# Attention in a decoder trunk: a group's scores ahead of the values' product of the four heads before it

## The edit

The values' product of four heads no longer stands at the end of its step. It is issued in the next step, behind the scores of that step's group (where there is one) and ahead of that step's transposes. Its own waits and matmuls are the same.

```diff
@@ -93,8 +93,6 @@
             for a, b, n, items in queue:
                 while items and (n - len(items)) * (b - a) < (st + 1 - a) * n:
                     yield items.pop(0)
-            if PV_LAG <= st < NS + PV_LAG and (st - PV_LAG) % PV_HEADS == PV_HEADS - 1:
-                yield ("pv", st)
 
     def merge(n):
         for mp in range(KD // 2):
@@ -1960,8 +1958,6 @@
                     mm.then_inc(vt_psum.sem, 1)
                 elif kind == "att":
                     tensor_attention(pe, l, it[1])
-                elif kind == "pv":
-                    tensor_values(pe, l, it[1])
                 elif kind == "branch":
                     n, mp = it[1], it[2]
                     slot = use_of(l, U_OF[it])[0]
@@ -2048,6 +2044,8 @@
                         j = keys(g + i)[2] % 4
                         pe.matmul(scores_of(g + i), qq[rows, j, q], kx[rows, kk], start=True, stop=True
                                   ).then_inc(scores_ready.sem, 1)
+            if PV_LAG <= st - 1 < NS + PV_LAG and (st - 1 - PV_LAG) % PV_HEADS == PV_HEADS - 1:
+                tensor_values(pe, l, st - 1)
             heads = transposed_at(st)
             for e, g in enumerate(heads):
                 nk = keys(g)[4]
```

## The computation

```python
def causal_block_attention(q, k, v, scale):
    ...
    def one_block(args):
        qb, start = args
        qpos = start + jnp.arange(BLOCK)
        s = jnp.einsum('bthd,bshd->bhts', qb, k).astype(jnp.float32) * scale
        s = jnp.where((key_pos[None, :] <= qpos[:, None])[None, None], s, NEG)
        p = jax.nn.softmax(s, axis=-1).astype(v.dtype)
        return jnp.einsum('bhts,bshd->bthd', p, v).reshape(B, BLOCK, -1)
```

## Where the time went without the edit

| | before |
|---|---|
| time, median of 3 runs (lowest to highest) | 2684.93 us (2684.84 to 2684.97) |
| the profiled execution, its own time | 2685.5 us |
| its span in the trace | 2683.4 us |
| TensorE busy | 2665.7 us |
| VectorE busy | 1482.4 us |
| ScalarE busy | 1119.1 us |
| granted TensorE clock, share of full | 0.998 |

### One profiled run, no edit

How to read it: one execution, slowest core, us unless ns; L and a number is a source line. 1 busy time by engine, 2 the same in 40 slices (tenths; PEclk the granted TensorE clock), 3 DMA queues, 4 the chain that set the end, 5 groups by cost and what they waited for, 6 DMA issues and landing times.

```text
span 2683.4 us, 36957 instructions
## 1 busy us (share of the span) xinstructions
PE 2665.7 (99%) x13120; PEld 2163.1 (81%) x13120; DVE 1482.4 (55%) x2466; ACT 1119.1 (42%) x1984; POOL 259.2 (10%) x333
## 2 busy tenths in 40 slices
PE   9999999999999999999999999999999999999999
PEld 6888887777787888888888888877777878888887
DVE  6665445567747556532366563455677375653323
ACT  4322245666545353322342222546665443532222
POOL 0111000112100001110011110002221000011100
PEclk9999999999999999999999999999999999999999
DMA  7655423112222416523245546222122224243232
GB/s 298 215 188 196 151 103 96 57 59 67 79 95 71 118 52 246 180 94 110 87 172 189 198 152 166 96 73 72 61 74 72 87 79 121 104 153 99 97 103 70
DMA packets 94793, 321.81 MB, mean 120 GB/s; under 512 B 16769, under 2 KB 17153, under 8 KB 93378
## 3 DMA queue, kind: packets, MB, share of 16 engines
q1 hardware_dynamic: 94658, 320.07, 35.9%
HBM read 316.72 MB, written 2.13 MB: 119 GB/s over the span
## 4 chain that ended last, share of the span: by engine, by line
PE 93%; DVE 3%; ACT 2%; issue 1%; DVEq 1%; DMA 0%; SPq 0%; ACTq 0%; POOL 0%; POOLq 0%
PE bank L522 21%; PE bank L524 21%; PE bank L523 21%; PE bank L531 7%; PE bank L530 7%; PE bank L529 7%; PE bank L2058 2%; PE bank L2080 2%; PE bank L2049 1%; PE bank L2036 1%; PE bank L1951 1%; PE bank L1776 1%; DVE w_low L506 1%; PE bank L2040 0%; ACT w_high L499 0%
## 5 line engine op out<-in xcount | busy, mean ns | idle before, releaser
L522 PE MATMUL bank<-h_high,w_high 128*128 128x512 f32 x2248 | 893.2, 397 | 1.6 <-DVE h_low L1616 0.9
L524 PE MATMUL bank<-h_high,w_low 128*128 128x512 f32 x2248 | 877.6, 390 | 0.0
L523 PE MATMUL bank<-h_low,w_high 128*128 128x512 f32 x2248 | 876.5, 390 | 0.0
L506 DVE TENSOR_TENSOR w_low<-w_raw,w_high 128x1024 fp32r<-128x1024 f32 x423 | 547.5, 1295 | 577.6 <-ACT w_high L499 575.1
L499 ACT ACTIVATE w_high<-w_raw 128x1024 fp32r<-128x1024 f32 x423 | 443.9, 1051 | 359.4 <-PE bank L531 317.8
L522 PEld LDWEIGHTS bank<-h_high,w_high 128*128 128x128 f32 x2248 | 422.9, 188 | 100.3 <-issue 14.4
L524 PEld LDWEIGHTS bank<-h_high,w_low 128*128 128x128 f32 x2248 | 422.7, 188 | 90.0
L523 PEld LDWEIGHTS bank<-h_low,w_high 128*128 128x128 f32 x2248 | 423.3, 188 | 85.6 <-issue 1.9
L529 PE MATMUL bank<-w_high,ffn_high 128*128 128x512 f32 x704 | 274.4, 390 | 0.0
L531 PE MATMUL bank<-w_low,ffn_high 128*128 128x512 f32 x704 | 274.0, 389 | 0.0
L530 PE MATMUL bank<-w_high,ffn_low 128*128 128x512 f32 x704 | 273.9, 389 | 0.0
(11 more groups left out here) (239 smaller groups left out, 2926.7 us busy)
## 6 DMA issues: line engine op xcount, KB each, us to landing
w_raw<-stream SPq DMA_DIRECT2D x438, 512.0 KB, 3.5
ada_raw<-ada SPq DMA_DIRECT2D x128, 512.0 KB, 3.6
ada_start<-ada SPq DMA_DIRECT2D x8, 1024.0 KB, 18.4
post_gain<-post_gain_row SPq DMA_DIRECT2D x6, 512.0 KB, 6.4
mixer_consts<-mixc SPq DMA_DIRECT2D x2, 1152.0 KB, 5.2
x<-x_in SPq DMA_DIRECT2D x4, 512.0 KB, 5.7
silu_c<-silu_row SPq DMA_DIRECT2D x4, 512.0 KB, 4.4
out<-x SPq DMA_DIRECT2D x8, 256.0 KB, 2.0
```

The lines of the kernel that those rows point to most:

```text
L506: eng.tensor_tensor(low[:, :], raw[:, slot], high[:, :].bitcast(F32), ALU.subtract).then_inc(lo_ready[slot].sem, 1)
L522: eng.matmul(o, a, rhs_h, start=first, stop=False)
L523: eng.matmul(o, a, rhs_l, start=False, stop=False)
L524: return eng.matmul(o, b, rhs_h, start=False, stop=last)
```

## Timing with the edit

Run time stayed within half a per cent, up by 0.15%.

| | before | after |
|---|---|---|
| time, median of 14 runs each | 2684.64 us (2681.82 to 2686.11) | 2687.82 us (2686.59 to 2690.69) |
| ratio, 95% interval | | 1.0015 (1.0008 to 1.0021) |
| the profiled execution | 2685.5 us | 2687.73 us |
| its span in the trace | 2683.4 us | 2685.7 us |
| granted TensorE clock, share of full | 0.998 | 0.999 |

The change costs 0.15%: 3.2 us by the medians, 2.1 to 5.6 us by the interval of the ratio. The granted clock does not explain it: the mean of the profiled execution is no lower after than before, and runs of the same mean clock differ by as much (the table in the experiments).

The account below looks back on a forecast made before the run. TensorE, busy for 99% of the span, was taken to set the pace, so only its idle time counts. 2684.9 us plus 3.3 of new waits minus 1.0 given back made 2687.2 us, range 2684.2 to 2690.8.

Parts of the forecast that it names:

- cover taken away from a wait: Scores reusing the previous group's banks wait for VectorE's read, no longer hidden by the values' product; 3.3 us over both layers.
- changes between the array's shapes: On TensorE, scores followed by values were taken as no worse; the cost of switching shapes should not change.
- Step 12: First-layer handover at 506.46: scores put first wait 0.96 us, 0.66 us more than before.
- Step 32: First-layer handover at 566.41: scores could be issued then, but VectorE's last read ends at 567.38; 0.97 us new wait.
- Step 20: Branch C handover given no term; most other handovers were said to have alternate banks or an early VectorE.
- The second layer: Its handovers were estimated to lose the same again as the first layer's 1.63 us, making 3.3 us.
- A stall: While TensorE stands still, VectorE and ScalarE catch up, shortening later waits of about 0.30 us; put at 1 us back.
- The other side: ScalarE copies and evicts later; TensorE waiting 0.3 us at 20 handovers would give 2693 us; chance of slower 0.15.
- The forecast sum of 2.3 us: Net loss over both layers: 3.3 us of new TensorE waits less 1.0 us given back.

## Review

### Why the time came out so

The main cause is five waits. When a group's scores are put ahead of the values' product, they wait at steps 12, 20 and 32 of the first layer and 12 and 32 of the second until VectorE has read the scores whose banks they take, and TensorE, busy for 99% of the span, stands still in that time: the values' product, which used to run then, now comes behind. Taken from the start of the last projection's product ahead of such a handover to that of the first one behind it, the five handovers are longer by 0.59, 0.46, 0.76, 0.59 and 0.76 us, 3.16 us in all, beside 3.2 us between the medians (2684.64 and 2687.82 us; the interval is 2.1 to 5.6 us). With the old order put back at these steps alone the kernel took 2683.35 us beside 2683.29 us for the kernel before; with the new order at these steps alone it took 2688.13 us; with the new order everywhere and a top-k round of VectorE (one step of the selection of keys for branch A) moved behind the read that the scores wait for, 2684.90 us. Among runs with the same mean granted clock, 0.998 of full, the medians are 2684.97 us before, 2688.37 us with the new order at these steps alone and 2684.93 us with the round moved.

Point by point:

- **The prediction said that only TensorE's idle time counts and that the end moves by little, 2687.2 us in a range of 2684.2 to 2690.8 us, likeliest within 0.2%.** Right: 2687.82 us, 0.15%. The mechanism, cover taken away from a wait, was the right one too.
- **It took changes between the array's shapes as costing the same in either order.** Right: handovers without a wait last the same to 0.01 us, 2.82 us at step 48 of the first layer in both orders. The Trainium skill, page "TensorEngine Tiling (Array Packing)", section "Key Properties", says that a change of the tiling mode drains the engine. The traces do not show a drain as such: both orders change shape as often and last equally long, and a further break into the products, tried in a kernel that issues all scores a step earlier, costs 0.20 us.
- **Step 12 was put at 0.66 us.** It was 0.59 us in each layer: a wait of 0.89 us, of which 0.30 us had been paid before. The prediction took these 0.30 us, which the profile counts from the modelled end of the product ahead, from 0.96 us counted from the earliest start of the next one; counted alike the difference is 0.59 us.
- **Step 32 was put at 0.97 us.** It was 0.76 us. In the first layer TensorE reached that step 0.94 us later than before, and VectorE's last read ended only 0.58 us later (567.96 in place of 567.38 us), so 0.36 us of the wait had already been stood; the scores then started 0.15 us behind the read, which had not been counted: 0.97 - 0.36 + 0.15 = 0.76.
- **Step 20 was not counted.** It cost 0.46 us in the first layer: 0.39 us of idle time by the profile, until VectorE's read ended at 529.96 us and the scores started at 530.02. The trace of before shows part of it, a last read that ends at 529.34 us, 0.21 us after the values' start:

```profile
529.13 1.09 PE L2080 MATMUL bank<-probs_t_C,v_mla 128*64 128x128 f32 x16
529.26 0.08 DVE L1412 DVE_READ_ACCUMULATOR2_ANT neg_max<- 128x1 f32 x1
```

In the second layer the read ends 0.07 us before the scores could start, before and after, and the step cost nothing.
- **The second layer was taken to cost the same again as the first, 1.63 us each.** It cost 1.35 us, the first 1.81 us: in sum 3.16 us for 3.3. That the sums agree so well is luck in part: steps 12 and 32 were put 0.56 us too high over both layers, and step 20 was left out with 0.46 us.
- **A stall was taken to give back 1 us, since VectorE and ScalarE catch up meanwhile.** This is the term that was mis-sized. No handover became shorter than before by it; what there was, 0.36 us at step 32 of the first layer, sits in that step's own figure. At step 20 it went the other way: TensorE came 0.43 us later and VectorE's read ended 0.62 us later. The forecast sum of 2.3 us is short of the measured 3.2 us by about this term.
- **The other side was that ScalarE would hold TensorE up, since values come later.** The delay is there but costs nothing. ScalarE's wait ahead of the copy of a block's result, before:

```profile
ACT y_high L932 <- PE bank L2080: 17.2, 6, 5.3
```

and after:

```profile
ACT y_high L930 <- PE bank L2078: 40.2, 20, 5.3
```

23 us more of waiting on ScalarE, while TensorE's wait for its evictions in branch C went from 1.4 to 1.5 us, and a single 0.2 us in branch A is new, which is also there in the kernel with the old order in that branch. Between two steps' transposes TensorE has products to run, and its list of waits shows no other wait for `probs_t`. With the old order at the three steps alone ScalarE still waits 33.8 us there, and the kernel is as fast as before.

Why these steps: the scores there take the banks of the group right before them, and a top-k round runs on VectorE just ahead of that group's last read (the first-layer reads end at 507.25, 529.96 and 567.96 us, 0.06, 0.06 and 0.15 us before the scores start). With the round behind the read the waits are gone. Such a round does not always make a wait: one stands ahead of the last read at step 24 of the first layer and step 20 of the second too, and there the read ends 0.14 and 0.07 us before the scores could start. Tenths of a microsecond decide. Where two sets of banks alternate, scores waited for nothing even when issued a whole step earlier; of the 24 groups that take the banks of the group right before them 17 then waited, 25.4 us in all.

TensorE did not step around such a wait with the values' product. The Trainium skill, page "PSUM — Partial Sum Buffer", section "Engine vs sequencer instructions", says that matmuls start and complete in program order; the trace agrees, since the values start behind the scores at each of these waits (568.75 us behind 568.11 us at step 32).

### What to carry to other kernels

On an engine that is always busy, two pieces of ready work could be swapped here at no cost, but a piece that has to wait should stand behind one that does not: ask of each swap which semaphore was being waited out under the work that is moved. Bringing forward a producer into a buffer helps no one until the last reader of the buffer is done; either give it a second buffer, or move work of the reader behind the read. Look at the places where the reader is late one by one, in every layer, since five of 44 handovers carry the whole loss here.

### What was not expected of the hardware

The order of products with differently shaped tiles (64 rows, 64 columns, full array) within one break makes no difference beyond 0.01 us, while each further break into a run of full products costs 0.20 us: 0.09 us since the next matmul behind a product of 512 columns starts 0.32 us after it rather than 0.23 us, and 0.11 us since the second product behind the scores starts 0.34 us after the first (behind transposes 0.31 us).
